# Moving the GLU projection of the next group into the first LayerNorm of the current group

## The edit

In layer 0 the GLU projection of group 0 is emitted ahead of the loop. In the loop, the GLU projection of group g + 1 is emitted inside the first LayerNorm of group g, through a callback, between the row scalings into xnb and the transposes. The row buffers xnb become four instead of two, all four scalings are emitted before the transposes, and the tails are put on their list before that part instead of after it, which holds for both layers. The input loads are split in two, for inT and for xin, each emitted after the last use of the tile before.

```diff
-                xnb = [sbt(es, "xnb%d" % i, [128, D], BF16) for i in range(2)]
+                xnb = [sbt(es, "xnb%d" % i, [128, D], BF16) for i in range(4)]
...
-                def layer_norm(gk, bk, dstT, B_dstT, store_rows=None, store_buf=None, store_sem=None):
+                def layer_norm(gk, bk, dstT, B_dstT, store_rows=None, store_buf=None, store_sem=None, mid=None):
...
-                    if dstT is not None:
-                        tps = {}
-                        for st in R4:
-                            xi_ = st % 2
-                            P.op(act, lambda e, st=st, xi_=xi_: e.activation(out=xnb[xi_][:, :], in_=rr_[:, st, :], func=AF.Identity,
-                                                                            scale=rstd[st][:, 0:1], bias=nmr[st][:, 0:1]),
-                                 reads=[B_stat[st], B_rr[st]], writes=[B_xnb[xi_]])
-                            for hh in range(2):
-                                pt, pbuf = next_ps()
-                                tps[(st, hh)] = (pt, pbuf)
-                                ptb = pt[:, :].bitcast(BF16)
-                                for j in range(4):
-                                    dtile = hh * 4 + j
-                                    P.op(pe, lambda e, j=j, dtile=dtile, ptb=ptb, xi_=xi_: e.transpose(
-                                        out=ptb[:, j * 128:(j + 1) * 128], in_=xnb[xi_][:, dtile * 128:(dtile + 1) * 128], identity=ident_b[:]),
-                                        reads=[B_xnb[xi_], B_const], writes=[pbuf], inc=(j == 3))
-                            if st >= 1:
-                                evac_T(st - 1, tps, dstT, B_dstT)
-                        evac_T(3, tps, dstT, B_dstT)
...
                     for st in R4:
                         pending.append(lambda st=st: tail(st))
 
+                    if dstT is not None:
+                        tps = {}
+                        for st in R4:
+                            P.op(act, lambda e, st=st: e.activation(out=xnb[st][:, :], in_=rr_[:, st, :], func=AF.Identity,
+                                                                    scale=rstd[st][:, 0:1], bias=nmr[st][:, 0:1]),
+                                 reads=[B_stat[st], B_rr[st]], writes=[B_xnb[st]])
+                        if mid is not None:
+                            mid()
+                        for st in R4:
+                            for hh in range(2):
+                                pt, pbuf = next_ps()
+                                tps[(st, hh)] = (pt, pbuf)
+                                ptb = pt[:, :].bitcast(BF16)
+                                for j in range(4):
+                                    dtile = hh * 4 + j
+                                    P.op(pe, lambda e, j=j, dtile=dtile, ptb=ptb, st=st: e.transpose(
+                                        out=ptb[:, j * 128:(j + 1) * 128], in_=xnb[st][:, dtile * 128:(dtile + 1) * 128], identity=ident_b[:]),
+                                        reads=[B_xnb[st], B_const], writes=[pbuf], inc=(j == 3))
+                            if st >= 1:
+                                evac_T(st - 1, tps, dstT, B_dstT)
+                        evac_T(3, tps, dstT, B_dstT)
                 def evac_T(st, tps, dstT, B_dstT):
...
-                load_inputs(0)
-                for grp in range(8):
-                    if layer == 0:
-                        fm_gated(inT, B_inT, wb_glu, "glu", 8, 8, "glu", zT, B_zT)
+                def load_inT(grp):
+                    src_fm = HTd if layer == 0 else attTd
+                    B_srcfm = B_HTd if layer == 0 else B_attTd
+                    P.dma(sp, inT[:, :, :], src_fm[:, grp * 512:(grp + 1) * 512].rearrange("(dt q) t -> q dt t", q=128), s_in,
+                          reads=[B_srcfm], writes=[B_inT])
+
+                def load_xin(grp):
+                    for st in range(4):
+                        if layer == 0:
+                            P.dma(sp, xin[:, st, :], rows(x, grp, st), s_xt, writes=[B_xin[st]])
+                        else:
+                            P.dma(sp, xin[:, st, :], rows(x2d, grp, st), s_xt, reads=[B_x2d], writes=[B_xin[st]])
+                    for st in range(4):
+                        B_xin[st].w = {s_xt: s_xt.v}
+
+                if layer == 0:
+                    load_inT(0)
+                    load_xin(0)
+                    fm_gated(inT, B_inT, wb_glu, "glu", 8, 8, "glu", zT, B_zT)
+                    load_inT(1)
+                    for grp in range(8):
                         tm_proj_resid(zT, B_zT, wb_out, "out", 8, xin, B_xin)
-                    else:
+                        if grp + 1 < 8:
+                            load_xin(grp + 1)
+
+                        def mid(grp=grp):
+                            if grp + 1 < 8:
+                                fm_gated(inT, B_inT, wb_glu, "glu", 8, 8, "glu", zT, B_zT)
+                                if grp + 2 < 8:
+                                    load_inT(grp + 2)
+                        layer_norm("mg", "mb", x1T, B_x1T, mid=mid)
+                        ffn(layer)
+                        layer_norm("fg", "fb", None, None, store_rows=lambda st, grp=grp: rows(x2d, grp, st), store_buf=B_x2d, store_sem=s_o)
+                else:
+                    load_inputs(0)
+                    for grp in range(8):
                         tm_proj_resid(inT, B_inT, wb_o, "o", 8, xin, B_xin)
-                    if grp + 1 < 8:
-                        load_inputs(grp + 1)
-                    layer_norm("mg", "mb", x1T, B_x1T)
-                    ffn(layer)
-                    if layer == 0:
-                        layer_norm("fg", "fb", None, None, store_rows=lambda st, grp=grp: rows(x2d, grp, st), store_buf=B_x2d, store_sem=s_o)
-                    else:
+                        if grp + 1 < 8:
+                            load_inputs(grp + 1)
+                        layer_norm("mg", "mb", x1T, B_x1T)
+                        ffn(layer)
                         layer_norm("fg", "fb", None, None, store_rows=lambda st, grp=grp: rows(y, grp, st), store_buf=B_y, store_sem=s_o)
                 flush_pending()
                 P.barrier()
```

More of the change, by code:

```diff
@@ L643, in dense_phase @@
                 B_xin = [Buf("xin%d" % i) for i in range(4)]
-                B_xnb = [Buf("xnb0"), Buf("xnb1")]; B_inT = Buf("inT"); B_zT = Buf("zT")
+                B_xnb = [Buf("xnb%d" % i) for i in range(4)]; B_inT = Buf("inT"); B_zT = Buf("zT")
                 B_x1T = Buf("x1T"); B_h2T = Buf("h2T"); B_sg = [Buf(), Buf()]; B_stat = [Buf("stat%d" % i) for i in range(4)]
```

## The computation

```python
    h = jax.nn.gelu(y).astype(x.dtype)
    val, gate = jnp.split(h @ w_glu, 2, axis=-1)
    z = val * jax.nn.sigmoid(gate)
    return (z @ w_out).astype(x.dtype)
...
def swiglu_ffn(x, w_gu, w_down):
    g, u = jnp.split(x @ w_gu, 2, axis=-1)
    return (jax.nn.silu(g) * u) @ w_down
...
        h = layer_norm(DEEPNORM_ALPHA * h + mix, ln_mix_g[i], ln_mix_b[i])
        h = layer_norm(DEEPNORM_ALPHA * h + swiglu_ffn(h, ffn_w_gu[i], ffn_w_down[i]),
                       ln_ffn_g[i], ln_ffn_b[i])
```

## The kernel as it stood

| | |
|---|---|
| time, median of 3 | 8618.26 us (8614.58 to 8703.09) |
| profiled execution, its time | 8614.58 us |
| its span (slowest core) | 8613.0 us |
| TensorE matmul busy | 6549.8 us (76%) |
| VectorE busy | 5736.2 us (67%) |
| ScalarE busy | 3376.3 us (39%) |
| window 1903 to 2090 us: TensorE / VectorE / ScalarE busy | 160.62 / 73.77 / 37.55 us of 187 |
| the same window: granted TensorE clock, DMA rate | 0.94, 154 GB/s |

### One profiled run, no edit

The page is one execution under the profiler, slowest core; times in us unless marked ns, Lnnn a source line. Parts: engine busy times, 40 slices in busy tenths (PEclk is TensorE's granted clock), DMA queues, the critical chain, the costliest instruction groups (busy, mean ns, idle before and its releaser), DMA issues.

```text
span 8613.0 us, 127155 instructions; the slowest of 8 cores (8589.5 to 8613.0 us)
## 1 busy us (share of the span) xinstructions
PE 6549.8 (76%) x36158; PEld 3316.0 (38%) x36488; DVE 5736.2 (67%) x6345; ACT 3376.3 (39%) x6720; POOL 3675.2 (43%) x2234
## 2 busy tenths in 40 slices
PE   0222228888888489898999988989899886887887
PEld 0211113333333244444444444444444443333333
DVE  5665653443333199898998989989899995344334
ACT  0022221122111356565665656656565563111111
POOL 1010000000000088888888888888888883000000
PEclk9755559999999666666665666666666556998998
DMA  7356014544453300000000000000000002444443
GB/s 81 54 86 93 30 45 150 160 148 154 149 166 116 95 1 1 10 1 10 1 3 9 1 10 1 4 7 1 10 1 6 1 1 93 155 130 155 144 152 105
DMA packets 472388, 547.27 MB, mean 64 GB/s; under 512 B 66656, under 2 KB 435296, under 8 KB 469088
## 3 DMA queue, kind: packets, MB, share of 16 engines
q1 hardware_dynamic: 449952, 447.87, 17.0%
q0 software_dynamic: 21760, 91.24, 6.4%
HBM read 538.02 MB, written 99.61 MB: 74 GB/s over the span
## 4 chain that ended last, share of the span: by engine, by line
PE 52%; DVE 22%; issue 10%; POOL 6%; ACT 5%; DMA 4%; DVEq 1%; another core or an unknown queue 0%; ACTq 0%; SPq 0%; POOLq 0%
PE psb L676 16%; DVE ipx L992 9%; PE psb L706 9%; PE psb L1029 7%; POOL wq L995 6%; PE psb L1006 6%; PE psb L973 5%; PE psb L922 3%; DVE x1T L773 2%; DVE stats L721 2%; PE psb L933 2%; ACT sig L980 1%; DVE sB L501 1%; DVE sA L499 1%; DMA BIG<-x 1%
## 5 line engine op out<-in xcount | busy, mean ns | idle before, releaser
L995 POOL TENSOR_TENSOR wq<-ipx 128x512 bf16<-128x512 f32 (+3 forms) x2016 | 3564.1, 1797 | 669.5 <-DVE ipx L992 255.1
L992 DVE TENSOR_TENSOR_SCAN ipx<-sig,ipx 128x512 f32<-128x512 f32 (+3 forms) x2304 | 3485.6, 1513 | 399.7 <-ACT sig L980 144.9
L980 ACT ACTIVATE sig<-psb 128x512 f32<-128x512 f32 (+3 forms) x2304 | 1301.2, 565 | 797.4 <-PE psb L973 472.3
L1006 PE MATMUL psb<-ident_b,wq 128*128 128x128 bf16 x8448 | 1180.1, 281 | 388.5 <-POOL wq L995 218.3
L676 PE MATMUL psb<-x1T,wslot 128*128 128x512 bf16 x5505 | 1238.1, 385 | 177.4 <-DVE x1T L773 171.3
L1014 ACT ACTIVATE wTs<-psb 128x512 bf16<-128x512 bf16 (+3 forms) x2304 | 1300.6, 565 | 167.5 <-PE psb L1006 153.2
L1029 PE MATMUL psb<-wTs,V 128*64 128x128 bf16 x8448 | 1247.9, 290 | 0.0
L1006 PEld LDWEIGHTS psb<-ident_b,wq 128*128 128x128 bf16 x8448 | 686.3, 121 | 1112.1 <-issue 1111.0
L106 POOL DMA_DIRECT2D x2d<-xt x32 | 17.1, 534 | 2226.5 <-DVE zT L690 1036.0
L973 PE MATMUL psb<-KT,QT 64*128 64x512 bf16 x1792 | 964.3, 538 | 1.7 <-ACT sig L980 1.7
L1029 PEld LDWEIGHTS psb<-wTs,V 128*64 128x64 bf16 x8448 | 754.0, 144 | 381.7 <-issue 308.8
(11 more groups left out here) (194 smaller groups left out, 5214.7 us busy)
## 6 DMA issues: line engine op xcount, KB each, us to landing
wslot<-wb_gu SPq DMA_DIRECT2D x160, 1024.0 KB, 7.6
wslot<-wb_dn SPq DMA_DIRECT2D x64, 1408.0 KB, 9.4
wslot<-wb_glu SPq DMA_DIRECT2D x32, 1024.0 KB, 5.4
wb_gu<-ffn_w_gu POOLq DMA_DIRECT2D x32, 512.0 KB, 103.5
BIG<-x SPq DMA_DIRECT2D x4, 4096.0 KB, 20.8
xin<-x SPq DMA_DIRECT2D x32, 512.0 KB, 5.1
wslot<-wb_out SPq DMA_DIRECT2D x16, 1024.0 KB, 7.9
wslot<-wb_gu SPq DMA_DIRECT2D x32, 512.0 KB, 4.2
```

What stands on the lines that cost most here:

```text
L980: P.op(act, lambda e: e.activation(out=sig[i][:, 0:W], in_=pz[:, 0:W], func=AF.Sigmoid, scale=-1.0), reads=[pzb], writes=[B_sig[i]])
L992: P.op(dve, lambda e: e.tensor_tensor_scan(out=ipx[b][:, lo:hi][:, ::-1], data0=sig[i][:, 0:W][:, ::-1], data1=sig[i][:, 0:W][:, ::-1], in ...
L995: P.op(pool if (k % 8) != 7 else dve, lambda e: e.tensor_tensor(out=wq[i][:, 0:W], in0=ipx[b][:, lo + 1:hi + 1], in1=ipx[b][:, lo:hi], op= ...
L1006: P.op(pe, lambda e, j=j: e.transpose(out=pwb16[:, j * 128:(j + 1) * 128], in_=wq[i][:, j * 128:(j + 1) * 128], identity=ident_b[:]), read ...
```

## On the chip

Run time went up by 1.4%.

The changed kernel takes 8875.21 us in the median of 12 runs, the kernel before 8628.95 us in the median of the 12 runs beside it; the ratio is 1.0144 with a 95% interval of [1.0095, 1.0193]: slower by 1.4%. The lowest times are 8710.40 and 8611.02 us, 99.4 us apart.

The account below looks back on a forecast made before the run. Layer 0's dense phase was taken as bounded by TensorE, 160.6 of about 187 us a group. Group 0 +28, six steady groups of +9 and the last -19.5 gave +62 us: 8675 us, range 8610 to 8720.

Parts of the forecast that it names:

- the GLU would stand about 10 us for its weights: First LayerNorm gap of layer 0: GLU weights, issued behind four xin loads, leave TensorE about 10 us idle per group.
- the output projection would wait 11.4 us for the tails: Output projection after the down-projection: 21.9 us until the first bank is freed, 10.5 us of matmuls, about 11.4 us idle.
- Its four terms there: Output projection wait: statistics until 9.5 us, four tails 10 us, lead 1.3 us, add 0.7 us, written as 21.9 us together.
- The wait for the last copy into x1T: Second gap around layer 0's first LayerNorm, about 10.7 us a group before the FFN, claimed to stay.
- layer 1: The other layer, claimed to change by nothing that counts.
- the steady group, forecast +9 us: Layer 0's steady groups: 34.4 us of idle time each against 25.1 us, about 9 us more, counted six times.
- group 0, forecast +28 us: First group of layer 0: 28 us longer, for an extra GLU in its norm.
- Group 7: Last group of layer 0, claimed to lose about 19.5 us of its time.
- The forecast +62 us: Whole kernel: group 0 +28 us, six steady groups 9 us each, last group -19.5 us.
- slower by over 1%: Outcome class for the whole kernel's time, given chance 0.18, beside 0.75 within 1% and 0.07 faster by over 1%.
- The strongest way to a faster kernel: Tails and weights cost TensorE nothing; first gap goes in seven groups, 75 us, time 8543 us; no chance of its own.
- the first sigmoid: GLU in the first norm: sigmoid queues behind four row scalings and a table load, about 17 us after the projection ends.

## Review

### Why the prediction was right in its direction and too small

**The cause of the outcome.** The new order fills one wait of TensorE and makes two as long. In the kernel before TensorE stood 10.7 us in each group for the first LayerNorm's statistics; the changed kernel has the GLU of the next group there, and that wait is gone. In its place TensorE waits 10.8 us in the output projection, because the four tails of the second LayerNorm (scale and shift of full rows) must leave VectorE before its first residual add can free a PSUM bank, and 10.9 us in the GLU, because its weight loads stand in the load queue behind xin loads that wait for those adds (how much is the late issue and how much the transfers that run beside them, no run separates). The measure is the phase, from the first GLU matmul to the last gate or up matmul of group 7 on an undisturbed core: 1462.5 us before and 1561.6 us after, +99.1. Giving the first norm rows of its own, with no flush of the tails in the output projection, takes 72.2 us off it; issuing the xin loads behind the GLU weights takes 33.1 us off; both together 99.7 us. (The kernels with rows of their own still share the row statistics between the two norms and so do not compute the reference; they are read for their time alone.)

**Right: what binds, and that the gap moves.** The prediction said that the GLU would stand about 10 us for its weights, behind the xin loads, and so use up what its move had saved; measured 10.9 us. It said that the output projection would wait 11.4 us for the tails; measured 10.8 us. (Its four terms there add up to 21.5 us, not the 21.9 that it wrote, and so to a wait of 11.0 us; from the start of the output projection to the first matmul behind the wait it is 21.3 us.) The wait for the last copy into x1T stayed, as forecast, and so did layer 1: the span of core 6 grew by 98.2 us, no more than the phase.

**The wait for the tails could be read before the change.** In layer 1 the output projection always came right behind the down-projection, and the kernel before shows the same wait there. TensorE's waits of that kernel, core 5, from 7000 us on:

```profile
PE psb L706 <- DVE rr__149 L713: 76.3, 7, 11.2
```

It is 76.3 us in seven groups. A stage of the same program that already has the new order is the best price list for it.

**Failed: the steady group, forecast +9 us, measured +13.0 us.** Six of them took 1126.7 us before and 1204.5 us after. The sum had waits alone, 34.4 against 25.1 us; the trace has 35.7 against 24.4 us, so that the waits alone make 11.3 us and not 9. And the sum put at nothing what a wait costs afterwards: the GLU and output matmuls of a group took 41.98 us before and 45.36 us after, 3.4 us more, as two more stops leave TensorE at the lower clock. The transposes gave 1.8 us back. In the stretch from the output projection to the FFN the granted clock was 0.81 in the changed kernel,

```profile
2124.14:2207.66 83.52, 47.83 (x225) 21.39 (x224) 54.21 (x113) 22.13 (x30) 2.13 (x4) 0.81 0.49 162
```

(columns: window, its length, busy time and count of TensorE, its weight loads, VectorE, ScalarE and GpSimd, then granted clock, DMA share and GB/s). Over the GLU and output projections of the kernel before (2041.67 to 2086.75 us) it was 1.00. Right behind the 10.81 us wait it was 0.50 from 2145 to 2147 us and 1.00 from 2149 us on: 1.2 and then 2.4 GHz. With 46 matmuls that nothing reads issued into the wait, the same 16 matmuls behind it take 3.61 us instead of 5.06. The Trainium skill, "TensorE: Matmul & The Clock Gate", section "What's actually happening", says: "the default state is throttled, and activity releases the throttle"; the trace agrees.

**Failed: group 0, forecast +28 us, measured +39.6 us.** Up to its first FFN group 0 took 71.2 us before and 110.8 us after. The prediction counted the extra GLU and left out that the load of group 1's inT is now issued in front of group 0's output weights, and that it waits until the GLU has read inT. So the output projection stands 8.8 us for its weights (1.9 us before, for zT), and its matmuls take 16.89 instead of 13.97 us behind that. This is read from the trace; no run moved that load.

**Group 7** gave back 18.5 us, forecast as 19.5. The forecast +62 us and the +99.1 us of the phase differ by 37 us: 24 in the steady groups, 12 in group 0, 1 in the last.

**The stated time.** The range ended at 8720 us, 1.1% above the 8628.95 us of the kernel before; the measured ratio is 1.0144 [1.0095, 1.0193], and the chance given to "slower by over 1%", which is where it falls but for the end of its interval, was 0.18, with 0.75 on "within 1%". The lowest run, 8710.40 us, lies inside the range and 99.4 us above the lowest before, which fits the phase; the median of 8875.21 us lies 155 us above the range, and most of that is the scatter of the runs and no term of the sum.

**The other side.** The strongest way to a faster kernel that the prediction named was that tails and weights would cost TensorE nothing, and 75 us would be won. With both new waits removed, by rows of their own for the first norm and by the later xin loads, the phase came out as before, 1461.9 against 1462.5 us, so this way did not win the 75 us. TensorE waits again for others in the norm: 5.4 us in the GLU, since the first sigmoid runs on ScalarE behind four row scalings and a table load, as the prediction had said, and 6.8 us among the transposes and 10.6 us before the FFN for VectorE, which runs from the first GLU product to the last copy into x1T, 40 us, with no stop longer than 0.5 us. Six steady groups then save 6.0 us, and group 0 costs 35.9 us, of which group 7 gives back 31.5. What less VectorE work in this stretch would win was not tried.

### What to carry to other kernels

Before work is pulled forward into a wait, ask what covered the place that it leaves: here the GLU had hidden the second norm's tails, and once it was gone they stood bare, with a wait as long as the one filled. Work that is put off must keep its inputs: tails taken later need statistics of their own as well as rows of their own. Follow every in-order queue through the new order, the load queue too: a load that waits for a late engine holds all loads behind it, and here one call moved by one stage was worth 33 us. Look for a stage of the same program that has the new order already, and count each new stop of TensorE with its slow restart, here 3.4 us a group for two stops.

### What was not expected of the hardware

The same 16 matmuls behind the same 10.81 us wait took 5.06 us on core 6 and 6.57 us on core 3 of one execution of the changed kernel: the granted clock was 1.00 again for the last eight on the one, and 0.50 for the first 5.8 us on the other. So the price of a restart is not a constant. Keeping TensorE busy during the waits (46 matmuls of 128x512, 10.09 us each time) cost no measurable time and brought only 6.6 us over the phase, less than the undisturbed cores of one execution lie apart (1561.6 to 1570.3 us), since the arrival of a load set the next start. And the 72.2 us of the rows of their own and the 33.1 us of the later xin loads, measured apart, gave 99.7 us together: the two waits were nearly independent, though one stands right behind the other.
